# The sums of squares of two norms in the last block, on GpSimd instead of VectorE

**Trace summary.** The page is one execution under the profiler, slowest core; times in us unless marked ns, Lnnn a source line. Parts: engine busy times, 40 slices in busy tenths (PEclk is TensorE's granted clock), DMA queues, the critical chain, the costliest instruction groups (busy, mean ns, idle before and its releaser), DMA issues.

```text
span 2744.1 us, 38000 instructions
## 1 busy us (share of the span) xinstructions
PE 2702.9 (98%) x14703; PEld 2605.9 (95%) x14703; DVE 1705.9 (62%) x3683; ACT 920.3 (34%) x1949; POOL 240.2 (9%) x180
## 2 busy tenths in 40 slices
PE   9989999999999999999999999999999999999998
PEld 7979999999999999999999999999999997899998
DVE  6975898865656665555675654746866536472644
ACT  5354434453532122444321233532112425211113
POOL 4422525331000000000000000000000000000000
PEclk9999999999999999999999999999999999999999
DMA  9748999877466666565666666466666576466665
GB/s 324 291 150 291 348 328 364 334 270 309 178 228 231 230 232 232 210 246 205 229 229 232 231 229 264 177 223 230 231 230 230 198 275 131 173 231 231 234 232 191
DMA packets 125117, 660.60 MB, mean 241 GB/s; under 512 B 22010, under 2 KB 22654, under 8 KB 55182
## 3 DMA queue, kind: packets, MB, share of 16 engines
q1 hardware_dynamic: 115790, 628.84, 63.8%
q10 hardware_dynamic: 9152, 29.36, 2.9%
HBM read 533.04 MB, written 125.11 MB: 240 GB/s over the span
## 4 chain that ended last, share of the span: by engine, by line
PE 93%; DVE 4%; ACT 2%; DMA 1%; issue 1%; POOLq 0%; SPq 0%; POOL 0%; DVEq 0%; ACTq 0%
PE proj L648 29%; PE proj L649 28%; PE proj L650 28%; PE m L829 1%; PE m L686 1%; PE m L858 1%; PE m L823 1%; PE m L859 1%; PE m L840 0%; DMA w_split<-w_kept 0%; PE m L648 0%; PE m L649 0%; PE m L650 0%; PE m L776 0%; DVE mix_room L1614 0%
## 5 line engine op out<-in xcount | busy, mean ns | idle before, releaser
L648 PE MATMUL proj<-h_split,w_split 128*128 128x416 f32 x2720 | 975.5, 359 | 7.4 <-DVE h_split L1695 2.6
L649 PE MATMUL proj<-h_split,w_split 128*128 128x416 f32 x2720 | 952.3, 350 | 0.0
L650 PE MATMUL proj<-h_split,w_split 128*128 128x416 f32 x2720 | 947.2, 348 | 0.0
L648 PE MATMUL proj<-f_split,w_split 128*128 128x416 f32 x1568 | 562.3, 359 | 12.1 <-DVE f_split L1916 5.8
L649 PE MATMUL proj<-f_split,w_split 128*128 128x416 f32 x1568 | 550.6, 351 | 0.0
L650 PE MATMUL proj<-f_split,w_split 128*128 128x416 f32 x1568 | 547.5, 349 | 0.0
L648 PEld LDWEIGHTS proj<-h_split,w_split 128*128 128x128 f32 x2720 | 510.1, 188 | 19.0 <-DVE h_split L1695 4.3
L650 PEld LDWEIGHTS proj<-h_split,w_split 128*128 128x128 f32 x2720 | 511.0, 188 | 9.9
L649 PEld LDWEIGHTS proj<-h_split,w_split 128*128 128x128 f32 x2720 | 511.4, 188 | 3.0 <-issue 1.0
L648 PEld LDWEIGHTS proj<-f_split,w_split 128*128 128x128 f32 x1568 | 295.2, 188 | 28.9 <-DVE f_split L1916 8.7
L1738 DVE SCALAR_TENSOR_TENSOR cv<-a_ext,vecs,cv 128x416 f32<-128x416 f32 (+1 forms) x480 | 305.3, 685 | 0.0
(11 more groups left out here) (284 smaller groups left out, 2216.6 us busy)
## 6 DMA issues: line engine op xcount, KB each, us to landing
w_split<-w_kept SPq DMA_DIRECT2D x432, 1024.0 KB, 4.8
w_kept<-w_split SPq DMA_DIRECT2D x108, 1024.0 KB, 6.4
w_raw<-in_w_units SPq DMA_DIRECT2D x216, 256.0 KB, 4.6
x_resid<-in_x ACTq DMA_DIRECT2D x5, 1664.0 KB, 13.1
out_y<-x_resid ACTq DMA_DIRECT2D x8, 832.0 KB, 9.2
rows<-in_x ACTq DMA_DIRECT2D x4, 832.0 KB, 8.1
w_raw<-in_x ACTq DMA_DIRECT2D x3, 832.0 KB, 11.8
qkv<-in_p ACTq DMA_DIRECT2D x5, 416.0 KB, 5.3
```

The costliest lines, as they stand in the source:

```text
L648: mm(dst, w_hi, a_hi, start=first, stop=False)
L649: mm(dst, w_hi, a_lo, start=False, stop=False)
L650: return mm(dst, w_lo, a_hi, start=False, stop=last)
```

**Old kernel.**

| what | value |
|---|---|
| median of 3 runs | 2747.46 us (2746.12 to 2750.63) |
| the profiled execution's own time, span | 2746.05 us, 2744.1 us |
| TensorE matmul busy | 2702.9 us, 98% |
| VectorE busy | 1705.9 us, 62% |
| ScalarE busy | 920.3 us, 34% |
| GpSimd busy | 240.2 us, 9%, 176 subtractions, the last begins at 630.1 us |
| low parts of the two stretches (L1695) | 8 from 2377.2 to 2389.9 us, 8 from 2695.5 to 2708.8 us (starts) |
| matmuls that waited for L1695 | 10 waits, 6.1 us |
| chain that ended last | PE 93%, DVE 4%, ACT 2%, DMA 1% |

**Task.**

```python
def rmsnorm(x, g):
    xf = x.astype(jnp.float32)
    y = xf * lax.rsqrt(jnp.mean(xf * xf, axis=-1, keepdims=True) + EPS)
    return (y * g.astype(jnp.float32)).astype(x.dtype)

    mix = jnp.concatenate([a, hm], axis=-1) @ w_out
    x = x + rmsnorm(mix, g_mix_post)

    up = rmsnorm(x, g_ffn_pre) @ w_up
    up, ffn_buf_new = causal_dwconv(up, ffn_buf, w_conv_ffn, b_conv_ffn)
    f = jax.nn.gelu(up[..., :D_FF], approximate=True) * up[..., D_FF:]
    x = x + rmsnorm(f @ w_down, g_ffn_post)

    x = x + (p @ w_ple) * jax.nn.sigmoid(rmsnorm(x, g_ple) @ w_ple_gate)
```

**Change tried.** In the last block the seven adds of squares of two norms (number 2, ahead of the up-projection, and number 4, ahead of the gate) leave VectorE's order and are issued by GpSimd, behind its last subtraction, each with waits for the square and for the add before it. ScalarE's squares, TensorE's totals and everything in the other blocks stay as they are.

```diff
+            def sum_squares_last(n):
+
+                for i in range(1, KD):
+                    pool.wait_ge(s_sq.sem, s_sq.done(NBLK - 1, 8 * n + i + 1))
+                    if i > 1:
+                        pool.wait_ge(s_squse.sem, s_squse.done(NBLK - 1, 8 * n + i))
+                    nc.gpsimd.tensor_tensor(sq_sum, sq[:, 0, :] if i == 1 else sq_sum, sq[:, i % 4, :],
+                                            ALU.add).then_inc(s_squse.sem, 2 if i == 1 else 1)
+
             for r in range(1, SPLITS):
                 if r not in SPLIT_ON_VECTOR:
                     low_part(r, r)
+            sum_squares_last(2)
+            sum_squares_last(4)
...
-                def add_residual_last(n, gain, n_after, m, low_gain, dst):
+                def add_residual_last(n, gain, m, low_gain, dst):
...
                             v.scalar_tensor_tensor(dst[:, i - 2, 1, :], x[:, i - 2, :], col(low_gain, i - 2),
                                                    dst[:, i - 2, 0, :].bitcast(F32), ALU.mult,
                                                    ALU.subtract).then_inc(s_h.sem, 1)
-                            sum_squares(n_after, [i - 2])
...
-                    add_residual_last(n_mix, "g_mix_post", n_ffn, m_ffn, "g_ffn_pre", h)
+                    add_residual_last(n_mix, "g_mix_post", m_ffn, "g_ffn_pre", h)
...
-                    add_residual_last(n_post, "g_ffn_post", n_ple, m_ple, "g_ple", f)
+                    add_residual_last(n_post, "g_ffn_post", m_ple, "g_ple", f)
```

**Predicted.** VectorE's order was taken to set the pace in both stretches; exclusion lifts a tile from 2.12 to 2.4 us, 1.7 us per norm plus some 0.4 at the last tiles, together 4.2 us slower: 2751.6 us, between 2746.5 and 2756.

**After the run.** The edit hardly moved the run time (+0.15%).

| | before | after |
|---|---|---|
| median of 20 runs | 2746.75 us (2743.25 to 2751.29) | 2750.68 us (2745.70 to 2754.00) |
| ratio | | 1.0015, 95% interval 1.0009 to 1.0021 |
| the profiled execution's own time, span | 2746.05 us, 2744.1 us | 2748.11 us, 2746.3 us |

A forecast was written before the change was run, and what follows sets the result against it.

The forecast's parts named there:

- VectorE's order sets the pace, and six adds of 0.51 us are worth 3.0 us per norm: In both changed stretches TensorE consumes tiles sooner than VectorE delivers them; six adds ahead of the last low part save 3.0 us.
- GpSimd's add takes 1.06 us: Estimate for one 416-column add on GpSimd, from a 512-column subtraction of 1.30 us; below the tile's time.
- Two SBUF operands on VectorE and GpSimd's work exclude each other, one operand from PSUM doesn't: Residual add and low part were to be shut out by GpSimd's operations, the scale not; 2.12 to 2.68 us per tile.
- GpSimd's add falls beside the scale every second time, which makes 2.4 us per tile and 2.1 us more per norm: In both stretches: 0.28 us more on six tiles, 1.7 us per norm, plus some 0.4 us at the last tiles.
- 0.4 us for the end: At the last tiles of each norm, where there is no scale, the exclusion was to cost some 0.4 us more.
- The last add ends before TensorE asks for the total: At the end of each norm GpSimd's last add should still end before TensorE wants the total.
- Behind the stretches TensorE runs to the end without a wait, so only the stretches count: Behind the two changed stretches TensorE was said never to wait, so what they gain or lose should reach the end.

**Why the prediction was right, and which terms were off.**

The forecast was 2751.6 us, 4.2 us slower; measured were 2750.68 us, 0.15% slower (1.0009 to 1.0021). The main cause is the forecast one: GpSimd's adds and VectorE's two-operand work shut each other out, and that costs more VectorE time than the adds did when VectorE made them. VectorE's own order in the two stretches, from the first scale to the last low part, became 1.23 and 0.69 us longer. With GpSimd's adds cut to 8 of 416 columns, all waits kept, the kernel took 2739.78 us, a ratio to before of 0.9979 where the full adds give 1.0015.

**VectorE's order sets the pace, and six adds of 0.51 us are worth 3.0 us per norm.** Right. With adds of 8 columns the two stretches, measured between VectorE's reciprocals of the norms, went from 21.71 and 23.91 us to 18.88 and 20.96; 0.39 us of the first gain are a low TensorE clock at its start in the kernel before.

**GpSimd's add takes 1.06 us.** Nearly: 1.10 to 1.13 us where it didn't wait, and up to 1.54 where it did.

**Two SBUF operands on VectorE and GpSimd's work exclude each other, one operand from PSUM doesn't.** Right, and it is about reading. The scale with its operand from PSUM stayed at 0.63 to 0.65 us, the low part went from 0.64 to 1.46 us, the residual add from 0.58 to 0.91 or 1.46. With GpSimd filling 416 columns with a constant instead of adding, all of them kept their lengths. The Trainium skill, page "SBUF — State Buffer", section "Who interferes with whom", says that a VectorE instruction with two SBUF inputs contends with a GpSimd instruction that reads SBUF, and not with one that only writes it; these runs agree on both halves.

**GpSimd's add falls beside the scale every second time, which makes 2.4 us per tile and 2.1 us more per norm.** The pattern was right in the first stretch (in the second some tiles lost both ways and some nothing), the size wasn't: two tiles took 4.39 us, 2.20 each, and the stretches grew by 1.10 and 0.97 us, 2.1 us together instead of 4.2. The mis-sized term is what one add takes from VectorE. The sum charged its whole 1.06 us, but a low part that stood behind it lost 0.82 us (1.46 less 0.64), and a residual add behind the scale 0.33. In the middle of a stretch two adds cost 0.82 + 0.33 = 1.15 us and two removed ones gave 1.02, nearly a draw; most of the loss is at its end, where no scale is left and a residual add lost another 0.88 us (1.46 less 0.58). The forecast had 0.4 us for the end.

**The last add ends before TensorE asks for the total.** Right: ahead of the up-projection it began at 2389.81 us and took 1.11, and TensorE's total began at 2393.30 without a wait.

**Behind the stretches TensorE runs to the end without a wait, so only the stretches count.** This is the step that failed, and it made the sum come out right by accident. TensorE does wait between them, for 1.8 us until 2413.2 us before and 2412.8 us after, and in the profile after the change its granted clock fell to 1.2 GHz just behind that wait: from 2414.1 to 2417.4 us its matmuls started 0.35 us apart instead of 0.19, and the unchanged work between the two stretches took 296.49 instead of 294.96 us. With throwaway matmuls, whose results nothing uses, in TensorE's waits the clock stayed up there, that work took 294.95 us, and the changed kernel took 2747.65 us, 1.0010 of the kernel before (1.0001 to 1.0019). So of the 4 us about 2 are the exclusion, and the rest goes best with the clock: 1.5 us in the profiled execution; 11 of the 20 timed runs had a mean granted clock of 0.994 or less against 4 of 32 of the kernel before; and among runs of one mean clock the changed kernel was 1.8, 3.9 and 2.4 us slower, where all runs differ by 4.3. That second part isn't settled: the intervals overlap, and what made the clock fall is open, since the kernel before has the same wait and no fall behind it.

**What to carry to other kernels.**

Before a two-operand operation is moved from VectorE to GpSimd, look for a place in the trace where GpSimd already runs: if VectorE's operations with two SBUF operands are longer there and those with a PSUM operand aren't (here a residual add of 1.12 us instead of 0.58, and a scale that kept its 0.63), the move buys only what falls beside the latter. What VectorE lost to one add here was less than the length of GpSimd's operation (0.33 to 0.88 us for an add of 1.1), so take it from a lengthened row and not from GpSimd's duration. And compare the untouched pieces of the span as well: here one of them was 1.5 us longer, at TensorE's lower clock.

**What was not expected of the hardware.**

- A GpSimd add that comes while a VectorE operation runs goes ahead of VectorE's next one with two SBUF operands, though VectorE issues that one right behind: each of the 1.46 us low parts stands behind such an add. By the records, in which GpSimd's ends are rough, the exclusion ends a little before the add does: an add of 1.12 us that began at 2382.65 let a residual add that was issued at 2383.32 end at 2384.23, 0.46 us behind the add's end at 2383.77, though that residual add needs 0.58.
- A read of 8 columns waits for VectorE's operation (0.49 instead of 0.23 us), as one of 416 does (1.36 instead of 1.12), while a fill of 416 columns runs beside it in 0.45 us.
- With throwaway matmuls in TensorE's waits its clock stayed up in the changed kernel (1.00 instead of 0.72 in both windows of the profile), but they gave the kernel before nothing measurable (1.0004, 0.9995 to 1.0013).
